# Gate columns of the input projection as plain products of unsplit x on four column tiles, with the row-sum product behind the second tile of a stage

## What was changed

Tile 0 of the mix is no longer made from split operands. Its 24 columns and 8 columns of zeros lie side by side in `gate_w`, a piece of one `wraw` slot; DVE multiplies them by the gains. PE multiplies them in plain fp32 with the unsplit `xT`: 16 products of 128x32 by 288, of which four in a row write to four different 32-column tiles of the array (`gate_tile`). So each quarter of the bank's partitions holds a sum over four of the sixteen blocks. DVE copies the bank to `gate_part` (the space of `negc`), and a product with `place`, a 128x72 matrix of ones and zeros, adds the quarters and puts the rows where tile 0 had them (`gate_fold`, a new step between tiles 1 and 2). `stat` of the mix moves from behind tile 0 to behind tile 1, and `stat` of the second SwiGLU from behind its first tile to behind its second; there `hi` and `lo` of the third tile move ahead of `root`. SP issues two small loads for the gate columns in place of three, and the loads or writes that would overwrite `gate_w` or `xT` wait for `gate_tile` as well.

```diff
-    STEPS = [("in", 0), ("in", 1), ("in", 2), ("gates", 0), ...
+    STEPS = [("in", 0), ("in", 1), ("gate_fold",), ("in", 2), ("gates", 0), ...
+    gate_w = wraw[:, IN0 % LOADS, 0:KT * 32].rearrange("p (k c) -> p k c", c=32)
+    gate_part = negc
...
                     if n < IN_TILES:
+                        if n == LOADS:
+                            sp.wait_ge(sem("w_used"), IN0 + 1)
                         load(IN0, 0, n, cols(win, 0, KT, IN_COL[n], P), KT)
...
-                if first_norm and j == 1 - f:
+                if first_norm and j == 1:
                     stat(FN[f])
...
+            def gate_tile():
+                pe.wait_ge(sem("lo_done"), IN0 + 1)
+                for k in range(KT):
+                    pe.wait_ge(sem("x_added"), XO0 - KT + k + 1)
+                    c = slice(k % 4 * 32, k % 4 * 32 + 32)
+                    last = pe.matmul(in_bank(0)[c, 0:N], gate_w[:, k, :], xT[:, k, :], start=k < 4, stop=k >= KT - 4)
+                last.then_inc(sem("w_used"), 1)
+
             def in_tile(t):
+                if t == 0:
+                    return gate_tile()
...
-                if t == 0:
+                if t == 1:
                     stat(1)
...
+                elif what == "gate_fold":
+                    to = claim(pe, "gate")
+                    pe.wait_ge(sem("gate_kept"), 1)
+                    pe.matmul(to[0:72, 0:N], place[:], gate_part[:], start=True, stop=True).then_inc(side_done("gate"), 1)
...
-            act.wait_ge(sem("w_small"), 32)
-            hi_mix(0)
+            act.wait_ge(sem("lo_done"), IN0 - LOADS + 1)
+            act.activation(gate_w[:, :, H_ATT + H_SSD:], ones[:].rearrange("p (k c) -> p k c", k=KT), ACT.Copy, scale=0.0)\
+                .then_inc(sem("hi_done"), 1)
             finish_x(1, KT - 1, 1, True)
...
                 hi(seg["up", f, 0], 0, 1, KT)
+                hi(seg["up", f, 0], 0, 2, KT)
             root(FN[f])
...
-            lo_mix(0)
+            w = gate_w[:, :, 0:H_ATT + H_SSD]
+            dve.tensor_tensor(w, w, spread(gains[:, 1, :], H_ATT + H_SSD), ALU.mult).then_inc(sem("lo_done"), 1)
             add_x(IN0 - 1, (IN0 - 1) % 4, 0, XO0 - KT, KT - 1, 0.5)
...
                     if i == 1:
                         lo_mix(2)
+                        dve.wait_ge(sem("w_used"), IN0 + 1)
+                        dve.tensor_copy(gate_part[:], in_bank(0)[:, 0:N]).then_inc(sem("gate_kept"), 1)
                         root(1)
...
-                            lo(0, 0, 2, KT)
+                        lo(base, 0, 2, KT)
                         root(FN[f])
```

More of the change, by code:

```diff
@@ L101, in build @@
     stack = fixed("stack", [P, NS])
+    place = fixed("place", [P, 72])
     bmask = fixed("bmask", [P, ND])
@@ L274, in windows @@
         return strided(ap, at, (HC + NT, ND), (1, NT))
-    STEPS = [("in", 0), ("in", 1), ("in", 2), ("gates", 0), ("in", 3), ("gates", 1), ("in", 4), ("gates", 2), ("in", 5)]
+    STEPS = [("in", 0), ("in", 1), ("gate_fold",), ("in", 2), ("gates", 0), ("in", 3), ("gates", 1), ("in", 4), ("gates", 2), ("in", 5)]
     STEPS += [("turn_gates",), ("in", 6), ("lam",), ("in", 7), ("suffix",)]
@@ L322, in build @@
         what, i = step[0], step[-1]
-        names = {"suffix": [("later",)], "turn_gates": [("nat",), ("dec",)],
+        names = {"suffix": [("later",)], "gate_fold": [("gate",)], "turn_gates": [("nat",), ("dec",)],
                  "turn_kv": [(x, b) for b in range(3) for x in "kv"],
@@ L464, in _ @@
                 slot = IN0 % LOADS
[L465 to L468, removed]
+                sp.dma_start(gate_w[:, :, 0:H_ATT], cols(win, 0, KT, O_F, H_ATT)).then_inc(sem("w_small"), 16)
+                sp.dma_start(gate_w[:, :, H_ATT:H_ATT + H_SSD], cols(win, 0, KT, O_DT, H_SSD))\
+                    .then_inc(sem(f"raw_ready{slot}"), 16)
                 wo = I["w_out"][0].rearrange("(a k p) c -> p a k c", a=4, p=P)
@@ L684, in _ @@
         pool.wait_ge(sem("xn_ready"), 2 * KT)
+        pool.wait_ge(sem("w_used"), IN0 + 1)
         pool.memset(qblk[:], 0.0)
@@ L1454, in _ @@
                     for j in range(2):
-                        if g or m > 1 or m == 1 and (f or j):
+                        if g or m > 1 or m == 1 and j:
                             hi(base + 2 * m, 0, j, KT)
@@ L1619, in _ @@
         dve.wait_ge(sem("stack_ready"), 1)
+        dve.tensor_scalar(place[:], ident[:, 0:72], 0.0, None, ALU.mult).then_inc(sem("place_zero"), 1)
+        dve.wait_ge(sem("place_zero"), 1)
+        for to, fr in ((slice(0, H_ATT), slice(0, H_ATT)), (SR, slice(H_ATT, H_ATT + H_SSD)), (slice(64, 72), slice(0, H_ATT))):
+            dve.tensor_copy(place[:, to], stack[:, fr])
         dve.tensor_reduce(bmask[:], stack[:].rearrange("p (b t) -> p b t", t=NT), AX.X, ALU.add)
@@ L1646, in take_in @@
                 if t == 0:
+                    acc = take(dve, "gate")[:, 0:N]
                     dve.wait_ge(sem("tables_ready"), 1)
@@ L1649, in take_in @@
                     dve.tensor_tensor(col[0:72, 1:2], col[0:72, 1:2], col[0:72, 0:1], ALU.mult)
-                    chain(dve.tensor_tensor(sc48[0:72, SC, :], acc[0:72, :], rms[0:72, :], ALU.mult))
+                    dve.tensor_tensor(sc48[0:72, SC, :], acc[0:72, :], rms[0:72, :], ALU.mult).then_inc(side_read("gate"), 1)
+                    copied(dve, "gate")
                     dve.tensor_scalar(sc48[0:72, SC, :], sc48[0:72, SC, :], col[0:72, 0:1], col[0:72, 1:2], ALU.mult, ALU.add)\
@@ L1727, in lo_mix @@
                     lo(OUT0, 0, n - IN_TILES, 8)
-            lo_mix(0)
+            dve.wait_ge(sem("w_small"), 16)
+            dve.wait_ge(sem(f"raw_ready{IN0 % LOADS}"), 16 * (IN0 // LOADS + 1))
+            dve.wait_ge(sem("hi_done"), IN0 + 1)
+            w = gate_w[:, :, 0:H_ATT + H_SSD]
+            dve.tensor_tensor(w, w, spread(gains[:, 1, :], H_ATT + H_SSD), ALU.mult).then_inc(sem("lo_done"), 1)
             add_x(IN0 - 1, (IN0 - 1) % 4, 0, XO0 - KT, KT - 1, 0.5)
@@ L2040, in _ @@
                     i = base + 2 * m
-                    if base or m != 1:
+                    if g or m != 1:
                         lo(base, 0, 2 * m, KT)
```

## The computation

```
def decoder_layer(x, lp, ...):
    x = x + 0.5 * swiglu(rmsnorm(x, lp['ffn1_norm']), lp['ffn1_w_gate'], lp['ffn1_w_up'], lp['ffn1_w_down'])
    m, st = token_mix(rmsnorm(x, lp['mix_norm']), lp, ...)
    x = x + m
    x = x + 0.5 * swiglu(rmsnorm(x, lp['ffn2_norm']), lp['ffn2_w_gate'], lp['ffn2_w_up'], lp['ffn2_w_down'])

def token_mix(xn, lp, ...):
    q, k, v, f_raw, z, xbc, dt_raw, g_raw, u_raw = jnp.split(xn @ lp['w_in'], splits, axis=-1)
    logf = jax.nn.log_sigmoid(f_raw + lp['fox_b_f'])
    dt = jax.nn.softplus(dt_raw + lp['ssd_dt_bias'])
    ...
```

## Baseline

| | us |
|---|---|
| median of 3 runs (2285.49 to 2292.38) | 2288.79 |
| profiled execution, its time | 2286.71 |
| profiled execution, its span | 2284.9 |
| PE busy in it | 2214.6 (97%) |
| DVE busy | 1204.8 (53%) |
| ACT busy | 818.9 (36%) |

### Its profile

One profiled execution on the slowest core, in us unless ns is written; L12 is line 12 of the kernel. 1 busy time (PEld: TensorE's weight loads), 2 busy tenths in 40 slices (PEclk: granted clock), 3 DMA queues, 4 the chain that ended last, 5 costly groups with the idle time before them and its releaser, 6 DMA issues.

```text
span 2284.9 us, 42031 instructions
## 1 busy us (share of the span) xinstructions
PE 2214.6 (97%) x17066; PEld 2159.1 (94%) x17066; DVE 1204.8 (53%) x1555; ACT 818.9 (36%) x798; POOL 161.1 (7%) x227
## 2 busy tenths in 40 slices
PE   6999999999999999999998899899999999999998
PEld 6999999999999999988887779899999999999998
DVE  5555445554445557556436776455445455445554
ACT  5333223333233344344343534333333333233333
POOL 2410000000000030100000312000000000000022
PEclk8999999999999999999999999999999999999999
DMA  7665666656665567656975665566566655566552
GB/s 187 171 169 153 169 165 164 166 160 166 170 167 161 146 163 202 181 168 187 283 223 151 177 185 168 150 165 165 157 171 166 167 158 165 159 166 167 155 164 87
DMA packets 696130, 386.51 MB, mean 169 GB/s; under 512 B 18216, under 2 KB 677836, under 8 KB 695192
## 3 DMA queue, kind: packets, MB, share of 16 engines
q1 hardware_dynamic: 691528, 378.79, 60.1%
q0 software_dynamic: 4112, 5.94, 1.0%
q10 hardware_dynamic: 384, 0.30, 0.1%
HBM read 373.86 MB, written 11.13 MB: 168 GB/s over the span
## 4 chain that ended last, share of the span: by engine, by line
PE 85%; DVE 6%; SPq 3%; ACT 2%; issue 2%; DMA 1%; ACTq 0%; POOL 0%; DVEq 0%; POOLq 0%
PE bank L803 28%; PE bank L805 27%; PE bank L804 27%; DVE wlo L1539 1%; SPq L492 1%; SPq L491 1%; ACT whi L1221 1%; PE bank L830 1%; DMA vpages<-cache_v 0%; PE bank L1018 0%; DMA kpage<-cache_k 0%; DVE snew L1967 0%; DVE lseg L1934 0%; PE bank L1185 0%; DVE xn_lo L1529 0%
## 5 line engine op out<-in xcount | busy, mean ns | idle before, releaser
L803 PE MATMUL bank<-xn_hi,whi 128*128 128x288 f32 x3536 | 1059.5, 300 | 25.0 <-DVE xn_lo L1529 11.2
L804 PE MATMUL bank<-xn_hi,wlo 128*128 128x288 f32 x3536 | 1050.5, 297 | 0.0
L805 PE MATMUL bank<-xn_lo,whi 128*128 128x288 f32 x3536 | 1046.8, 296 | 0.0
L1539 DVE TENSOR_TENSOR wlo<-wraw,whi 128x2048 fp32r<-128x2048 f32 (+3 forms) x341 | 726.5, 2131 | 392.5 <-ACT whi L1221 392.0
L1221 ACT CAST whi<-wraw 128x2048 fp32r<-128x2048 f32 (+3 forms) x341 | 605.5, 1776 | 754.5 <-PE bank L805 744.3
L803 PEld LDWEIGHTS bank<-xn_hi,whi 128*128 128x128 f32 x3536 | 670.3, 190 | 35.0 <-DVE wlo L1539 19.4
L805 PEld LDWEIGHTS bank<-xn_lo,whi 128*128 128x128 f32 x3536 | 673.0, 190 | 0.0
L804 PEld LDWEIGHTS bank<-xn_hi,wlo 128*128 128x128 f32 x3536 | 671.4, 190 | 0.1
L805 PE MATMUL bank<-h_lo,whi 128*128 128x288 f32 x1376 | 407.0, 296 | 0.0
L803 PE MATMUL bank<-h_hi,whi 128*128 128x288 f32 x1376 | 406.1, 295 | 0.0
L804 PE MATMUL bank<-h_hi,wlo 128*128 128x288 f32 x1376 | 404.9, 294 | 0.0
(11 more groups left out here) (357 smaller groups left out, 1137.5 us busy)
## 6 DMA issues: line engine op xcount, KB each, us to landing
wraw<-ffn_w_gate SPq DMA_DIRECT2D x86, 1024.0 KB, 5.9
wraw<-ffn_w_up SPq DMA_DIRECT2D x86, 1024.0 KB, 5.8
wraw<-ffn_w_down SPq DMA_DIRECT2D x64, 960.0 KB, 5.6
wraw<-w_in SPq DMA_DIRECT2D x40, 1024.0 KB, 6.5
wraw<-ffn_w_down SPq DMA_DIRECT2D x32, 832.0 KB, 5.2
kpage<-cache_k SPq DMA_DIRECT2D x64, 256.0 KB, 3.0
vpages<-cache_v SPq DMA_DIRECT2D x64, 256.0 KB, 3.8
wraw<-w_out SPq DMA_DIRECT2D x64, 256.0 KB, 3.6
```

What stands on the lines that cost most here:

```text
L803: pe.matmul(out, hi, rhs_hi, start=nth == 0, stop=False)
L804: pe.matmul(out, lo, rhs_hi, start=False, stop=False)
L805: return pe.matmul(out, hi, rhs_lo, start=False, stop=nth == nk - 1)
L1539: dve.tensor_tensor(tile_ap(wlo, s, nk), tile_ap(wraw, (base + j) % LOADS, nk), tile_ap(whi, s, nk).bitcast(F32), ALU.subtract).then_inc(s ...
```

## Expected

PE, busy 97% of the span, bounds the kernel, but DVE's queue sets the mix's tile 5. Mean 1.25 plus clock 2.07 gives +3.3 us on 2286.71, 2290.0; the median lies 2.1 higher, so 2292, range 2286.5 to 2296.5.

## Measured

Change in run time: +0.24%.

The changed kernel takes 2290.75 us (median of 12 runs, 2287.18 to 2295.69); the kernel before 2287.32 (12 runs, 2278.37 to 2293.9, the three of the table above among them). The ratio is 1.0024 with a 95% interval of 1.0012 to 1.0035: slower by 2.7 to 8.0 us. The forecast was +3.3 us and 2292.

The account below looks back on a forecast made before the run.

Parts of the forecast that it names:

- Idle time ahead of tile 1: Mix's start: tile 1 begins 1.81 us earlier, at 866.67, and PE idles 3.6 us before it.
- Mean 1.25 us later: Mix's start: row-sum product now behind tile 1, so the mean comes at 873.86 against 872.61.
- the clock's 2.07 on top: Mix's tile 1: half clock after PE's pause costs 2.07 us, middle of 1.46 and 2.68, delaying the mean.
- The rival in which the clock holds: Mix's tile 1: granted clock stays 1.00, sum only +1.25 us, 2290; chance 0.12.
- Tile 5 follows the mean: Mix: tile 5 begins when DVE's queue allows, 22.64 us after the mean, not when PE is free.
- The rival in which PE's gain stays: Mix: DVE's queue is not the limit, only tile 1's earlier start remains, -1.8 us, 2287; chance 0.11.
- column tiles one after the other: Mix's start: gate products take 8.2 us, no idle time or half clock, +3.8 us, 2292.6; chance 0.04.
- The second SwiGLU's wait moves by one tile: Second SwiGLU's start: PE's wait moves from ahead of tile 2 to ahead of tile 3; nothing gained.
- the bound named for a short half clock: Second SwiGLU's start: if half clock is short there, -1.2 us (1.46 in place of 2.68).
- The rest ... cost nothing: Small operations at program start, changed loads and DVE's multiplication by the gains: no cost in time.

Follow-up runs that it names:

- e10: Kernel before with a 64-byte-a-row spare tile ahead of `xn_hi`, shifting x and h to 64 bytes past a multiple of 128; 2269.95 us, ratio 0.9932.
- e4: The padded change with the mix's row-sum product directly behind the gate products instead of behind tile 1; 2275.3 us, ratio 0.9953 to the kernel before.
- e6: Kernel before with only the second SwiGLU's part of the change; 2283.12 us, ratio 0.9999.
- the shifted one: Kernel before with a spare tile ahead of `bmask`, no instruction edited: 32 bytes a row 2288.22 us, ratio 1.0007; 64 bytes 2280.92 us, ratio 0.9985.
- the padded change: Changed kernel with `place` 80 columns wide in memory (320 bytes a row instead of 288); 2280.06 us, ratio 0.9972 to the kernel before.
- the two kernels at the end: Padded change with early row-sum product, x and h 64 bytes past a multiple of 128, without and with constant products filling PE's pause; 2268.98 and 2267.49 us.

## Afterwards

### Why the prediction was right, and where it was not

- **Idle time ahead of tile 1**: right. 1.81 us earlier was forecast, and 1.81 measured (5.92 behind the last down product, against 868.48 - 860.75 = 7.73); the pause 3.55 us for 3.6, the narrow products 2.15 for 2.05.
- **Mean 1.25 us later and the clock's 2.07 on top**: right in mechanism. Against the last down product the mean is 3.62 us later, 2.37 of it half clock, so 1.25 without. The clock's term was 0.3 too small. The rival in which the clock holds falls in this execution. What was held against it, the pause's length, does not rule it out: e10 shows full clock behind 3.44 us. So this term was not certain, and how large it comes out differs from one execution to the next.
- **Tile 5 follows the mean**: right, 22.64 us in both; with the mean early (e4) the waits go. The rival in which PE's gain stays falls, and so does that of column tiles one after the other.
- **The second SwiGLU's wait moves by one tile**: right (e6); the -1.23 of this execution is the bound named for a short half clock.
- **"The rest ... cost nothing"**: this step failed. I had priced the new tile's instructions, four small operations in DVE's idle time, and not its 288 bytes, which moved h. The runs show +3.85 us in the down products, as large as the whole forecast.
- **The time**: near the forecast by luck. What the forecast was made of, the two starts of stages, comes to +2.4 in the traces; the 3.85 us that it left out and 1.3 in the rest of the mix bring the traces to +7.3. That the medians lie 3.4 us apart, for 3.3 forecast, and inside the range, does not confirm the sum.

What is not settled is what the change is worth in time once the place of h is the same. Two pairs of kernels compare that. At 32 bytes the changed kernel stands against the shifted one as 1.0024 to 1.0007, 4 us slower; at 64 bytes the padded change stands against the shifted one as 0.9972 to 0.9985, 3 us faster, though its trace shows 2.6 us lost at the mix's start (37.16 against 34.56). In both pairs the intervals overlap. Nor is it known why the kernel with the early row-sum product is 7 us faster than the 64-byte shift (0.9953 to 0.9985, intervals apart), when its tile 5 begins no earlier (34.71 against 34.56). Pauses that are followed by half clock in one execution and not in another (3.40 us before, 3.44 in e10) may hide or add such amounts; no run separates them. So the mix's loss and its cause are shown in the traces; its size in the time is not.

### What to carry to other kernels

Removing products from the head of a stage pays only if what they covered is ready: here they covered the next tile's split and the row sums, and the pause that came in their place cost half clock as well. A sum needed by a long chain on another engine is better put into the first pause there is than behind the next tile (here the mean came 6 us earlier by it). And a new tile in the middle of a memory plan is an edit to everything behind it: compare the pitch of untouched products before crediting a change with a difference of less than a per cent.

### What was not expected of the hardware

With weights that begin at a multiple of 128 bytes, the pitch of the fp32r products (128x128 by 288, full clock) depends on where the moving operands begin: 133.33 ns with both 0 bytes past a multiple of 128, 134.27 at 32, 132.15 at 64 and 96, and 133.18 with a shift by 128. `m_hi` and `m_lo`, which lie 32 and 0 past one in the kernel before (133.32 ns), had 132.3 at 64 and 32. Each block reads `m_hi` twice and `m_lo` once; if every product's pace went by its own operand's place, 32 and 0 would give (2 x 134.27 + 133.33)/3 = 133.96. So it is not one operand's place alone. Nor is the place within 128 bytes all of it: the two kernels at the end have h at 64, but elsewhere within 512 bytes, and an h pitch of 132.30. Why it is so, no run here tells.
